# x fetched and normalised in two halves of the tokens in a hybrid attention layer on eight cores

## The edit

x is loaded in 8 pieces of two chunks by 256 tokens: the four pieces of tokens 0 to 255, the two adaLN blocks of chunk 0, the four pieces of tokens 256 to 511, and then the first projection weights. Squares, sums, variances, roots and their spread are made once for each half. Chunk 0 is multiplied per half: its 18 products of 512 tokens become 36 of 256, and the second half's square sums stand between the products of the first half. ScalarE cuts the first weights after it has copied the first half's roots, and squares the second half behind that. From chunk 1 on the products are as before. The dummy products change from 12, three times 2, 2 and 4 to 16, four times 3, 4, 6 and 6. The diff, cut to its core:

```diff
-XPARTS = ((0, 2), (2, 4), (4, 6), (6, 7), (7, 8))
-XPIECE = (0, 0, 1, 1, 2, 2, 3, 4)
+HALF = SEQ // 2
+NPIECE = KD // 2
...
+        SUM_BANK = (bank[0], bank[6])
+        ROOTS = (RSTD_BANK[:, 0:2 * P], MISC_BANK[:, 2 * P:4 * P])
...
-            for i, (k0, k1) in enumerate(XPARTS):
-                sp.dma_start(xT[:, k0:k1, :], d["xT"][:, k0:k1, 0:SEQ]).then_inc(x_in[i], 16)
+            def x_half(half):
+                t = slice(HALF * half, HALF * half + HALF)
+                for j in range(NPIECE):
+                    sp.dma_start(xT[:, 2 * j:2 * j + 2, t], d["xT"][:, 2 * j:2 * j + 2, t]).then_inc(x_in[NPIECE * half + j], 16)
+            x_half(0)
             for n, u in enumerate(UNITS):
                 if n >= NRAW:
                     sp.wait_ge(*released[UNITS[n - NRAW]])
                 kind, i = u
                 w = WIDTH[kind]
                 sp.dma_start(raw[:, n % NRAW, 0:w], d[kind][i]).then_inc(raw_landed[n % NRAW], 16)
+                if u == ("ada", 1):
+                    x_half(1)
...
-            for m in (0, 2):
+            def roots(m):
                 pool.wait_ge(var_done, m + 2)
                 pool.tensor_tensor(rstd_col[:, m:m + 2], var[:, m:m + 2], mhalf[:, m:m + 2], ALU.pow).then_inc(root_done, 1)
...
-            for n in range(7):
+            roots(0)
+            low(0)
+            roots(2)
+            for n in range(1, 7):
                 low(n)
...
-            for j in range(KD // 2):
-                act.wait_ge(x_in[XPIECE[2 * j]], 16)
-                if j >= 2:
-                    act.wait_ge(sq_summed, 2 * j - 3)
-                act.activation(sq_even[:, j % 2, :], xT[:, 2 * j, :], ACT.Square).then_inc(even_done, 1)
+            def square_even(half, j):
+                act.wait_ge(x_in[NPIECE * half + j], 16)
+                if half:
+                    act.wait_ge(var_ready, 1)
+                act.activation(sq_even[:, j, :], xT[:, 2 * j, HALF * half:HALF * half + HALF], ACT.Square).then_inc(even_done, 1)
+            def keep_roots(half):
+                act.wait_ge(rstd_ready, half + 1)
+                act.activation(rstd[:, HALF * half:HALF * half + HALF], ROOTS[half], ACT.Copy).then_inc(rstd_done, 1)
+            def scale_shift(c, t):
+                act.activation(h_hi[:, c, t], xT[:, c, t], ACT.Identity, bias=shift[:, c:c + 1], scale=amul[:, c:c + 1])\
+                   .then_inc(h_hi_done, 1)
+            for j in range(NPIECE):
+                square_even(0, j)
+            keep_roots(0)
...
-            for c in range(KD):
+            high(0)
+            square_even(1, 0)
+            act.wait_ge(xn_done, 1)
+            act.wait_ge(mod_done, 2)
+            scale_shift(0, slice(0, HALF))
+            for j in range(1, NPIECE):
+                square_even(1, j)
+            act.wait_ge(xn_done, 2)
+            scale_shift(0, slice(HALF, HALF + P))
+            keep_roots(1)
+            for c in range(1, KD):
                 high(c)
-                act.wait_ge(xn_done, c + 1)
+                act.wait_ge(xn_done, c + 2)
                 act.wait_ge(mod_done, 2 * c + 2)
-                n = SEQ // 2 if c == 0 else SEQ
-                act.activation(h_hi[:, c, 0:n], xT[:, c, 0:n], ACT.Identity, bias=shift[:, c:c + 1], scale=amul[:, c:c + 1])\
-                   .then_inc(h_hi_done, 1)
-                if c == 0:
-                    act.activation(rstd[:, :], RSTD_BANK[:, :], ACT.Copy).then_inc(rstd_done, 1)
+                scale_shift(c, slice(0, SEQ))
...
-            for j in range(KD // 2):
...
-                dve.tensor_tensor(sq_odd[:, j % 2, :], x_odd, x_odd, ALU.mult).then_inc(odd_done, 1)
+            def square_odd(half, j):
+                dve.wait_ge(x_in[NPIECE * half + j], 16)
+                x_odd = xT[:, 2 * j + 1, HALF * half:HALF * half + HALF]
+                dve.tensor_tensor(sq_odd[:, j, :], x_odd, x_odd, ALU.mult).then_inc(odd_done, 1)
+            def variances(half):
+                dve.wait_ge(var_ready, half + 1)
+                for m in range(2):
+                    dve.tensor_tensor_reduce(out=h32[:, 32 * m:32 * m + 32], in0=SUM_BANK[half][:, 32 * m:32 * m + 32],
+                                             in1=ident32[:, :], scale=1.0 / DM, scalar=EPS, op0=ALU.mult, op1=ALU.add,
+                                             accum_out=var[:, 2 * half + m:2 * half + m + 1]).then_inc(var_done, 1)
...
+            for j in range(NPIECE):
+                if j == 2:
+                    dve.wait_ge(ident_in, 16)
+                    link(dve.tensor_reduce(ident32[:, :], ident.rearrange("p (g t) -> p t g", g=4), AX_X, ALU.add))
+                square_odd(0, j)
+            variances(0)
...
+            def normalise_first(half):
+                t = slice(HALF * half, HALF * half + HALF)
+                if half == 0:
+                    dve.wait_ge(rstd_done, 1)
+                else:
+                    dve.wait_ge(rstd_ready, 2)
+                dve.tensor_tensor(xT[:, 0, t], xT[:, 0, t], ROOTS[half], ALU.mult).then_inc(xn_done, 1)
...
-            def cut_h(c):
...
-            dve.tensor_tensor(xT[:, 0, :], xT[:, 0, :], RSTD_BANK[:, :], ALU.mult).then_inc(xn_done, 1)
+            def h_whole(c, t):
+                dve.tensor_scalar(h32[:, t], xT[:, c, t], amul[:, c:c + 1], shift[:, c:c + 1], ALU.mult, ALU.add).then_inc(h32_done, 1)
+            def h_rest(c, t):
+                dve.tensor_tensor(h_lo[:, c, t], h32[:, t], h_hi[:, c, t].bitcast(F32), ALU.subtract).then_inc(h_cut, 1)
+            first, second = slice(0, HALF), slice(HALF, SEQ)
             ada_copy(0)
+            normalise_first(0)
+            modulation(0)
+            dve.wait_ge(mod_done, 2)
+            dve.wait_ge(xn_done, 1)
+            h_whole(0, first)
+            square_odd(1, 0)
+            dve.wait_ge(h32_done, 1)
+            dve.wait_ge(h_hi_done, 1)
+            h_rest(0, first)
+            for j in range(1, NPIECE):
+                square_odd(1, j)
+            dve.wait_ge(h_cut, 1)
+            variances(1)
+            normalise_first(1)
+            dve.wait_ge(xn_done, 2)
+            q4 = slice(HALF + P, SEQ)
+            dve.tensor_scalar(h_hi[:, 0, q4], xT[:, 0, q4], amul[:, 0:1], shift[:, 0:1], ALU.mult, ALU.add).then_inc(h_hi_done, 1)
+            h_whole(0, second)
+            dve.wait_ge(h32_done, 2)
+            dve.wait_ge(h_hi_done, 3)
+            h_rest(0, second)
             for c in range(KD):
-                modulation(c)
-                cut_h(c)
+                if c:
+                    modulation(c)
+                    dve.wait_ge(mod_done, 2 * c + 2)
+                    dve.wait_ge(xn_done, c + 2)
+                    h_whole(c, slice(0, SEQ))
+                    dve.wait_ge(h32_done, c + 2)
+                    dve.wait_ge(h_hi_done, c + 3)
+                    h_rest(c, slice(0, SEQ))
...
+            def spread_roots(half):
+                pe.wait_ge(root_done, half + 1)
+                for m in range(2):
+                    last = pe.matmul(ROOTS[half][:, m * P:m * P + P], rstd_col[:, 2 * half + m:2 * half + m + 1].to_broadcast([P, P]),
+                                     ident, start=True, stop=True)
+                last.then_inc(rstd_ready, 1)
...
+                if c == 1:
+                    pe.wait_ge(var_done, NT)
...
+            def square_sums(half, j):
+                for done, sq in ((even_done, sq_even), (odd_done, sq_odd)):
+                    pe.wait_ge(done, NPIECE * half + j + 1)
+                    for g in range(4):
+                        last = pe.matmul(SUM_BANK[half][32 * g:32 * g + 32, 0:2 * 32], ones[:, 0:32],
+                                         sq[:, j, :].rearrange("p (m g t) -> p g m t", m=2, g=4)[:, g],
+                                         start=(j == 0 and sq is sq_even), stop=(j == NPIECE - 1 and sq is sq_odd))
+                if j == NPIECE - 1:
+                    last.then_inc(var_ready, 1)
...
-            keep_awake(12)
...
-                    last.then_inc(var_ready, 1)
+            keep_awake(16)
+            for j in range(NPIECE):
+                square_sums(0, j)
+                keep_awake(3)
             pe.wait_ge(ident_in, 16)
             pe.wait_ge(silc_done, 1)
-            keep_awake(2)
+            spread_roots(0)
+            keep_awake(4)
             ada_half(0, 0)
-            pe.wait_ge(root_done, 1)
-            spread_roots(range(2))
-            pe.wait_ge(root_done, 2)
-            spread_roots(range(2, NT)).then_inc(rstd_ready, 1)
             ada_half(0, 1).then_inc(ada_ready, 1)
             columns(0)
-            keep_awake(4)
-            for c in range(2):
-                pe.wait_ge(hi_done, c + 1)
-                pe.wait_ge(h_hi_done, c + 2)
+            keep_awake(6)
+            def first_chunk(half, wgt, h, first=False):
+                t = slice(HALF * half, HALF * half + HALF)
                 for i in range(6):
-                    if c == 0 and i == 5:
```

(117 more changed lines are left out.)

## The program it belongs to

```python
shift, scale, gate = jnp.split(jax.nn.silu(c) @ w_ada + b_ada, 3, axis=-1)
h = rms_norm(x, g_pre) * (1.0 + scale[:, None, :]) + shift[:, None, :]
proj = h @ w_in
(fq, fk, fv, ff, fz, nq, kc, vc, ks, vs, kw, vw, ng, nz) = jnp.split(proj, offsets, axis=-1)
# forgetting attention (FoX) and native sparse attention (NSA) heads, gated with SiLU
y = jnp.concatenate([y_fox, y_nsa], axis=-1) @ w_out
return x + gate[:, None, :] * rms_norm(y, g_post)
```

## Where the time went without the edit

| what | before |
|---|---|
| measured, slowest core, median of 3 | 172.83 us |
| span of the profiled execution, its slowest core (core 3) | 170.6 us |
| spans of the 8 cores in it | 168.9 to 170.6 us |
| granted TensorE clock, die 0 and die 1 | 0.993 and 0.996 |
| TensorE busy with products | 160.6 us, 94% |
| VectorE, ScalarE, GpSimd busy | 88.4, 64.4, 51.7 us |
| moved by DMA | 39.83 MB, 234 GB/s over the span |
| TensorE's first projection product | 21.80 us |

### Profiler output for the unedited kernel

One profiled execution on the slowest core, in us unless ns is written; L12 is line 12 of the kernel. 1 busy time (PEld: TensorE's weight loads), 2 busy tenths in 40 slices (PEclk: granted clock), 3 DMA queues, 4 the chain that ended last, 5 costly groups with the idle time before them and its releaser, 6 DMA issues.

```text
span 170.6 us, 3144 instructions; the slowest of 8 cores (168.9 to 170.6 us)
## 1 busy us (share of the span) xinstructions
PE 160.6 (94%) x1217; PEld 115.4 (68%) x1217; DVE 88.4 (52%) x189; ACT 64.4 (38%) x129; POOL 51.7 (30%) x44
## 2 busy tenths in 40 slices
PE   6589889999999999999999999999999999999990
PEld 6466556667766875368899888677787876556660
DVE  0142455674466448967851035895893477105312
ACT  3130233333043128724231253459837243145120
POOL 3001644263540502799943060323343000000001
PEclk9956999999999999999999999999999999999998
DMA  5899999999999997799977295033853899995001
GB/s 93 199 303 324 339 318 320 327 305 299 263 346 297 320 344 276 165 291 302 350 178 214 73 319 171 0 125 123 273 173 120 259 262 332 331 299 237 0 0 67
DMA packets 15135, 39.83 MB, mean 234 GB/s; under 512 B 3088, under 2 KB 3600, under 8 KB 15120
## 3 DMA queue, kind: packets, MB, share of 16 engines
q1 hardware_dynamic: 14832, 39.51, 74.7%
q10 hardware_dynamic: 288, 0.11, 0.4%
HBM read 39.35 MB, written 0.26 MB: 232 GB/s over the span
## 4 chain that ended last, share of the span: by engine, by line
PE 67%; issue 22%; DMA 4%; DVE 2%; POOL 1%; ACT 1%; POOLq 0%; ACTq 0%; DVEq 0%
PE bank L887 14%; PE bank L889 12%; PE bank L888 12%; PE bank L1030 4%; PE bank L911 4%; DMA kon<-in_consts 4%; PE bank L1079 2%; PE bank L942 2%; PE bank L937 2%; PE bank L994 2%; PE bank L990 2%; PE bank L1214 2%; PE bank L999 2%; PE bank L1188 2%; PE bank L1233 1%
## 5 line engine op out<-in xcount | busy, mean ns | idle before, releaser
L343 POOL TENSOR_TENSOR w_lo<-raw,w_hi 128x768 fp32r<-128x768 f32 (+2 forms) x24 | 39.3, 1646 | 48.3 <-ACT w_hi L387 48.2
L887 PE MATMUL bank<-w_hi,h_hi 128*128 128x264 f32 (+1 forms) x64 | 23.0, 359 | 0.0
L887 PE MATMUL bank<-h_hi,w_hi 128*128 128x512 f32 x52 | 21.7, 416 | 0.0
L888 PE MATMUL bank<-w_lo,h_hi 128*128 128x264 f32 (+1 forms) x64 | 21.6, 337 | 0.0
L889 PE MATMUL bank<-w_hi,h_lo 128*128 128x264 f32 (+1 forms) x64 | 21.5, 337 | 0.0
L889 PE MATMUL bank<-h_hi,w_lo 128*128 128x512 f32 x52 | 20.4, 393 | 0.0
L888 PE MATMUL bank<-h_lo,w_hi 128*128 128x512 f32 x52 | 20.4, 392 | 0.0
L387 ACT ACTIVATE w_hi<-raw 128x768 fp32r<-128x768 f32 (+2 forms) x24 | 16.5, 696 | 10.1 <-DMA raw<-in_w 5.2
L395 ACT ACTIVATE h_hi<-xT,shift,amul 128x512 fp32r<-128x512 f32 (+1 forms) x8 | 6.3, 789 | 27.2 <-DVE amul L592 27.2
L1030 PE MATMUL bank<-raw,h_own 128*64 128x512 f32 x64 | 16.0, 607 | 0.0
L497 ACT ACTIVATE pT<-bank 128x512 f32<-128x512 f32 x12 | 7.1, 596 | 18.1 <-PE bank L1214 18.1
(11 more groups left out here) (205 smaller groups left out, 258.1 us busy)
## 6 DMA issues: line engine op xcount, KB each, us to landing
raw<-in_ada SPq DMA_DIRECT2D x16, 512.0 KB, 13.1
raw<-in_wq SPq DMA_DIRECT2D x8, 512.0 KB, 13.1
raw<-in_gate SPq DMA_DIRECT2D x8, 512.0 KB, 4.3
raw<-in_wz SPq DMA_DIRECT2D x8, 512.0 KB, 7.7
raw<-in_wo SPq DMA_DIRECT2D x8, 512.0 KB, 10.1
raw<-in_w SPq DMA_DIRECT2D x8, 384.0 KB, 12.0
raw<-in_w2nd SPq DMA_DIRECT2D x8, 260.0 KB, 8.8
raw<-in_fv SPq DMA_DIRECT2D x8, 256.0 KB, 5.9
```

The source lines that it names most:

```text
L343: pool.tensor_tensor(w_lo[:, s, 0:w], raw[:, UNIT[u] % NRAW, 0:w], w_hi[:, s, 0:w].bitcast(F32), ALU.subtract).then_inc(split_done, 1)
L887: pe.matmul(dst, l_hi, r_hi, start=start, stop=False)
L888: pe.matmul(dst, l_hi, r_lo, start=False, stop=False)
```

## Forecast, written ahead of the run

The prediction took the loads to set the pace where the change acts, with TensorE busy behind the head. It summed 172.8 + 3.2 for chunk 1's later start + 1.0 for the clock to 177.0 us, between 174.6 and 179.4.

## On the chip

Change in run time: +4.2%.

The changed kernel takes 179.45 us (median of 4 runs, 178.34 to 180.85) against 172.53 us for the kernel before on the same chip: a ratio of 1.0421, 95% interval 1.0372 to 1.047. The ratio is formed of fast runs alone, and 7.3 us follow from it; the two medians differ by 6.9. The profiled execution of the changed kernel took 180.21 us and spans 178.3 us on the slowest core, core 4.

A forecast was written before the change was run, and what follows sets the result against it.

The forecast's parts named there:

- a late head is paid in full: TensorE behind the head: busy without a gap, 6.00 of 6.00 from 22 to 28 us, so a later start costs fully.
- the weights land at 18.0 us as before: First projection weights: no bytes added, so the same landing, 18.0 us; x in rows half as long may make it later.
- the first products start two microseconds earlier, 1.9 behind the cut: TensorE's first projection products: start at 19.9 us, after cut 0.84, one square about 0.4 and the first half's h 0.60.
- ScalarE's in-order queue, with the squares behind the cut, moves the second half's statistics: ScalarE: the second half's squares now stand behind the cut of the first weights, which moves its statistics; no separate size.
- The tail: Chunk 0: products and sums until 23.6 us, second half's statistics and h without overlap until 26.6, chunk 1 at 30.8, 3.2 later.
- half clock would cost about 1: TensorE: idle from about 17 to 19.5 us, so a lowered clock during the first products would cost about 1 us more.
- The starting point: Start of chunk 1 in the kernel before: 27.58 us, against which the forecast set 30.8 us.

## Afterwards

### Why the forecast had the side right and the size too small

Two marks are used here: "the cut" is ScalarE's first cut of projection weights into hi and lo, which starts when these weights land, and "chunk 1" the first product of full width behind chunk 0, behind which both kernels make the same products.

The main cause of the loss is that the second half's statistics became a serial tail: TensorE makes their sums between the first half's products, and behind these come variances, roots, spread, normalising and h, with no other work beside them, before the second half can be multiplied. On cores at full clock chunk 1 started 14.1 us behind the cut, in the kernel before 8.8. With the sums put ahead of the first products, VectorE's squares ahead of the first rest of h (its lo part) and the spread between the first half's products, it started 10.9 us behind the cut on five cores at full clock, and the kernel took 176.58 us instead of 179.45.

- **That a late head is paid in full.** Right: on the slowest core chunk 1 starts 7.9 us later and the span is 7.7 longer.
- **That the weights land at 18.0 us as before.** Off by 0.5: the cut starts at 18.0 in the median of the cores, before at 17.5 (18.39 against 18.01 on the two profiled cores).
- **That the first products start two microseconds earlier, 1.9 behind the cut.** The 1.9 was right: 1.79 on every core. The gain came out smaller, because it was read from a core that had run mostly at half clock in the head: the six cores at full clock had 3.15 there, so it is 1.4.
- **That ScalarE's in-order queue, with the squares behind the cut, moves the second half's statistics.** This step failed. With the four squares put ahead of the cut the first products came 0.3 us earlier, chunk 1 stayed at 14.1 on the seven cores at full clock, and the kernel took 178.59 us. It was the order on TensorE and VectorE that moved chunk 1, by 3.2 us. Nor is it the late landing of x's second half: with x fetched whole before the adaLN blocks chunk 1 came 1.1 later still.
- **The tail, which the forecast summed to 12.8 us from the cut to chunk 1, 3.2 more than before.** The mechanism was right, the size too small, and this is the term that was short by most: 14.1 on cores at full clock, 5.3 more than before. The spread of the roots starts 7.65 behind the cut where the sum had 6.8. About 0.6 of that is a wait that the sum left out: VectorE makes the first rest of h in 1.29 us instead of 0.42, in front of the odd squares, and so the first group of products and sums takes 1.88 us where the next takes 1.27. From the second half's first product to chunk 1 it is 4.8 us where the sum had 4.2: the products take 2.6 instead of 2.2 and the wait for chunk 1's h 0.98 instead of 0.8.
- **That half clock would cost about 1.** Mis-sized for the profiled execution, which took 180.21 us. On its slowest core chunk 1 starts 16.9 us behind the cut instead of 14.1, so 2.8. About 0.9 of this is six dummy products, which took 2.5 us at half clock and kept the spread waiting for 1.0 after the roots were done (27.16 + 0.69 = 27.85, spread at 28.87), where a core at full clock had 0.1. With ten more dummy products in the idle time ahead of the second half's sums no core fell in the profile, the slowest core stood 0.3 above the median instead of 3.0, and the kernel took 178.21 us, 1.2 less, with overlapping intervals. So over several executions the clock costs little more than the forecast's 1; what was too small is its price on a core that falls.
- **The starting point.** The forecast added to 27.58 us on a core that had itself a granted clock of 0.57 from 8 to 16 us. Counted from the cut that core took 9.4 us to chunk 1 where cores at full clock took 8.8, so the tail was measured against a start that was 0.6 too late.

On the two profiled cores the account is: landing 0.4, chain from the cut 9.4 to 14.1 at full clock, 4.7, half clock 2.8; together 7.9. Against 3.2 + 1.0 in the forecast, every term of this execution was short. The clock apart, the median core of the profile went from 169.8 to 175.3 us, 5.5 more, where the forecast had 3.2. The 179.45 lies just above the forecast's upper bound of 179.4.

Of the 5.3 us from cut to chunk 1 at full clock, 3.2 are thus shown to be the place of the sums, the odd squares and the spread. The other 2.1 remain with the sums in front. In that run's timeline chunk 0 takes 8.0 us from its first product to chunk 1 where the kernel before takes 5.7. Of the 2.3 between them about 0.3 is the spread between the products, 0.33 a wait for the second half's h and 0.97 a wait for chunk 1's h; the rest, about 0.7, is not broken down further (36 half-width products stand there for 18). Chunk 1's h is made from the adaLN block that stands behind the second half's first three products, as its bank holds the second half's sums until their variances are made; from the start of this block to chunk 1 it is 4.1 us in the kernel before and 4.2 in the changed one. No run moved it, so that its place causes the wait of 0.97 is likely, not shown. A run meant to measure the cost of the split alone, with x fetched whole first and all statistics of the second half ahead of the first products, did not bring them ahead of the cut: chunk 1 started 12.0 to 14.5 us behind it. So what the split costs by itself stays open.

### What to carry to other kernels

Splitting the input to start earlier pays only if the second part's preparation runs beside the first part's work; if its reductions sit between the first products in the same queue, the products wait for a tail that was hidden before. Count the new start from the operand that lands last (here the weights), since that bounds the gain: here the first products came 1.4 us earlier, and the full-width products behind them 5.3 us later, counted from that landing on cores at full clock. When the time is that of the slowest of several cores, read a tail on a core at full clock and price the clock apart, over all cores.

### What was not expected of the hardware

VectorE's subtraction for the first rest of h (its lo part) took three times as long when it started beside GpSimd's subtraction of the weights. Core 4, timeline of the changed kernel:

```profile
19.31 1.83 POOL L351 TENSOR_TENSOR w_lo<-raw,w_hi 128x768 fp32r<-128x768 f32 x1 [7.21 <-ACT w_hi L410]
...
20.13 1.29 DVE L639 TENSOR_TENSOR h_lo<-h,h_hi 128x256 fp32r<-128x256 f32 x1 [2.91 <-ACT h_hi L399]
...
30.68 0.42 DVE L639 TENSOR_TENSOR h_lo<-h,h_hi 128x256 fp32r<-128x256 f32 x1
```

The first ends at 21.42, 0.3 us after GpSimd's, as if it had waited for it; the same operation with GpSimd idle took 0.42. The page "SBUF — State Buffer" of the Trainium skill, section "Who interferes with whom", says that a VectorE instruction with two SBUF inputs contends with a GpSimd instruction that reads SBUF, and that the one that issues first holds the shared ports; the trace agrees: GpSimd's began first (19.31 us), and VectorE's took 1.29 us against 0.42. The kernel before has it too: there VectorE's first part of h took 1.12 us on core 0, where it began 0.96 us into GpSimd's subtraction, and 0.49 us on core 3, where GpSimd's had ended.

In the profile of the changed kernel the clock fell on a single core, the one on which TensorE had sat idle longest before the second half's sums: 2.45 us on core 4, 0.68 to 1.70 on the others, which kept 1.00. It was at 0.91 from 20 to 22 us and at 0.50 from 22 to 28. The length of this idle stretch alone does not say which core falls: with the sums ahead of the first products, cores that had sat idle for 1.94 and 1.41 us there fell (0.51 and 0.50 from 22 to 24 us), and cores with 2.63 and 2.18 us kept 1.00. With the stretch filled by dummy products no core fell in either profile: in the changed kernel with ten more of them, and with the sums in front with 14 more.
